# Expert down weights in three slots of whole rows instead of four slots of 256 columns

## The edit

The down matrix is cut by rows instead of by columns: three slots of 512 rows, each row whole (1024 floats, 4 KB), four rows on each partition, 2.1 MB a slot. The slots of an expert number 11 instead of 12; `e_ring` keeps its size. TensorE takes a down slot as 8 matmuls of 512 columns, four for each half of the output, and accumulates both halves over the three slots. So both halves are complete only after the last slot. ACT's copy of the first half now waits for a new semaphore, `y0_ps`, which TensorE raises after the first half's last matmul, and `scatter(0)` moves from behind down slot 2 to behind the last slot, just ahead of `scatter(1)`.

```diff
-E_COLS = 256
 GK = 2
-NS = 12
 EARLY = 4
+NGU = 8
+NS = NGU + FB
+DOWN_AT = (NGU - EARLY) * GK * E_FF
...
+    at = DOWN_AT + (i - NGU) * (P // CAP) * D
+    return m.e_ring[:, at:at + (P // CAP) * D].rearrange("p (j n) -> p j n", n=D)
...
     else:
-        src = I["w_e_down"][0, e, :, (i - 8) * E_COLS:(i - 7) * E_COLS]
-    sp.dma_start(expert_place(m, i), src.rearrange("(k p) n -> p k n", p=P)).then_inc(m.e_landed[i], 16)
+        src = I["w_e_down"][0, e, :, :].rearrange("(j b p) n -> b p j n", b=FB, p=P)[i - NGU]
+    sp.dma_start(expert_place(m, i), src).then_inc(m.e_landed[i], 16)
...
-                act.wait_ge(used, e * NS + 10)
+                act.wait_ge(y0_ps, e + 1)
                 act.activation(ysb[:, 0:BANK], ps[:, DOWN[0], :], ACT.Copy).then_inc(y_act, 1)
...
-                for i in range(4):
-                    pe.wait_ge(landed[8 + i], e * 16 + 16)
-                    for b in range(FB):
+                for b in range(FB):
+                    pe.wait_ge(landed[NGU + b], e * 16 + 16)
+                    for h in range(2):
                         for j in range(J):
-                            mm = pe.matmul(ps[j * CAP:(j + 1) * CAP, DOWN[i // 2], (i % 2) * NC:(i % 2 + 1) * NC],
-                                           hT[:, b, j * CAP:(j + 1) * CAP], place(8 + i)[:, j * FB + b, :],
-                                           start=b == 0, stop=b == FB - 1)
+                            mm = pe.matmul(ps[j * CAP:(j + 1) * CAP, DOWN[h], :], hT[:, b, j * CAP:(j + 1) * CAP],
+                                           place(NGU + b)[:, j, h * BANK:(h + 1) * BANK], start=b == 0, stop=b == FB - 1)
+                        if b == FB - 1 and h == 0:
+                            mm.then_inc(y0_ps, 1)
                     mm.then_inc(used, 1)
-                    if i == 2:
-                        pe.wait_ge(y_act, e + 1)
-                        scatter(0)
+                pe.wait_ge(y_act, e + 1)
+                scatter(0)
                 pe.wait_ge(y_dve, e + 1)
                 scatter(1)
```

More of the change, by code:

```diff
@@ L1116 @@
 FB = FJ // P
-E_COLS = 256
 GK = 2
-NS = 12
 EARLY = 4
+NGU = 8
+NS = NGU + FB
+DOWN_AT = (NGU - EARLY) * GK * E_FF
 def expert_place(m, i):
-    n = E_FF if i < 8 else E_COLS
-    ring = m.ring[:, i * GK * E_FF:(i + 1) * GK * E_FF] if i < EARLY else m.e_ring[:, i - EARLY, :]
-    return ring.rearrange("p (k n) -> p k n", n=n)
+    if i < EARLY:
+        return m.ring[:, i * GK * E_FF:(i + 1) * GK * E_FF].rearrange("p (k n) -> p k n", n=E_FF)
+    if i < NGU:
+        return m.e_ring[:, (i - EARLY) * GK * E_FF:(i - EARLY + 1) * GK * E_FF].rearrange("p (k n) -> p k n", n=E_FF)
+    at = DOWN_AT + (i - NGU) * (P // CAP) * D
+    return m.e_ring[:, at:at + (P // CAP) * D].rearrange("p (j n) -> p j n", n=D)
 def load_expert(sp, m, I, e, i):
-    if i < 8:
+    if i < NGU:
         w = I["w_e_gate"] if i < 4 else I["w_e_up"]
         r = (i % 4) * GK * P
-        src = w[0, e, r:r + GK * P, :]
+        src = w[0, e, r:r + GK * P, :].rearrange("(k p) n -> p k n", p=P)
     else:
-        src = I["w_e_down"][0, e, :, (i - 8) * E_COLS:(i - 7) * E_COLS]
-    sp.dma_start(expert_place(m, i), src.rearrange("(k p) n -> p k n", p=P)).then_inc(m.e_landed[i], 16)
+        src = I["w_e_down"][0, e, :, :].rearrange("(j b p) n -> b p j n", b=FB, p=P)[i - NGU]
+    sp.dma_start(expert_place(m, i), src).then_inc(m.e_landed[i], 16)
 def experts(nc, m, I, st):
@@ L1156, in experts @@
         J = P // CAP
-        NC = E_COLS
         ACC = (0, 1, 2, 3)
@@ L1162, in experts @@
         LOGIT, AFF, SLOT = 0, 6, 7
-        m.e_ring = sb("e_ring", [P, NS - EARLY, GK * E_FF])
+        m.e_ring = sb("e_ring", [P, DOWN_AT + FB * J * D])
         xgT = sb("xgT", [P, DC, N_EXP * CAP])
@@ L1198, in experts @@
                              "y_act", "y_dve", "scattered"))
+        y0_ps = sem("y0_ps")
         def place(i):
@@ L1299, in _ @@
                 pe.wait_ge(gs_ready, e + 1)
-                for i in range(8):
+                for i in range(NGU):
                     pe.wait_ge(landed[i], e * 16 + 16)
@@ L1386, in _ @@
                 dve.wait_ge(sg_ready, e + 1)
-                dve.wait_ge(used, e * NS + 8)
+                dve.wait_ge(used, e * NS + NGU)
                 dve.tensor_tensor(hs[:, :], ps[:, UP, 0:FJ], sg[:, :], ALU.mult).then_inc(h_ready, 1)
@@ L1390, in _ @@
                 dve.tensor_copy(hT[:, :, :].rearrange("p b c -> p (b c)"), ps[:, GATE, 0:FJ]).then_inc(hT_ready, 1)
-                dve.wait_ge(used, e * NS + 12)
+                dve.wait_ge(used, e * NS + NS)
                 dve.tensor_copy(ysb[:, BANK:], ps[:, DOWN[1], :]).then_inc(y_dve, 1)
@@ L1408, in _ @@
             with pool.Fori(0, N_EXP - 1) as e:
-                pool.wait_ge(used, e * NS + 8)
+                pool.wait_ge(used, e * NS + NGU)
                 take_hot(e + 1)
```

## The program it belongs to

```python
def _expert_choice_ffn(x, norm_g, w_router, w_e_gate, w_e_up, w_e_down):
    xn = _rmsnorm(x, norm_g)
    aff = jax.nn.softmax((xn @ w_router).astype(jnp.float32), axis=-1)
    cap = CAPACITY_FACTOR * S // N_EXPERTS
    gate, idx = lax.top_k(jnp.swapaxes(aff, 1, 2), cap)
    xg = xn[bidx, idx]
    h = (jax.nn.silu(jnp.einsum('becd,edf->becf', xg, w_e_gate))
         * jnp.einsum('becd,edf->becf', xg, w_e_up))
    yo = jnp.einsum('becf,efd->becd', h, w_e_down) * gate[..., None].astype(xg.dtype)
    return jnp.zeros((B, S, D), yo.dtype).at[bidx, idx].add(yo)
```

## The kernel as it stood

| | us |
|---|---|
| median of 3 runs | 1723.43 |
| lowest, highest | 1721.76, 1723.63 |
| profiled execution, first to last instruction | 1720.2 |
| expert transfers in it, first issue in the block to the last copy of the sums | 366.1 to 1133.7 |
| TensorE busy | 1319.8 (77%) |
| DVE busy | 548.6 (32%) |
| ACT busy | 512.4 (30%) |
| POOL busy | 363.1 (21%) |

### One profiled run, no edit

One profiled execution on the slowest core, in us unless ns is written; L12 is line 12 of the kernel. 1 busy time (PEld: TensorE's weight loads), 2 busy tenths in 40 slices (PEclk: granted clock), 3 DMA queues, 4 the chain that ended last, 5 costly groups with the idle time before them and its releaser, 6 DMA issues. The chain is left out here.

```text
span 1720.2 us, 19582 instructions
## 1 busy us (share of the span) xinstructions
PE 1319.8 (77%) x7848; PEld 864.2 (50%) x7848; DVE 548.6 (32%) x864; ACT 512.4 (30%) x733; POOL 363.1 (21%) x163
## 2 busy tenths in 40 slices
PE   7977788868566554555665555679999999999998
PEld 7855566654211111111221111257788877778886
DVE  3687875641000000000000000046333362653343
ACT  5534445322000000000000000044444355754342
POOL 0363444620000000000000000027322316222221
PEclk9987999899877889887778888899999999999999
DMA  6432233659999999999999999995565546345550
GB/s 222 154 129 75 74 98 120 224 227 387 388 388 388 388 389 393 397 397 396 389 388 388 388 389 391 397 324 171 170 196 180 186 154 196 123 139 185 189 183 25
DMA packets 226924, 446.75 MB, mean 260 GB/s; under 512 B 8376, under 2 KB 155192, under 8 KB 226880
## 3 DMA queue, kind: packets, MB, share of 16 engines
q1 hardware_dynamic: 225248, 445.29, 72.4%
q10 hardware_dynamic: 1632, 0.87, 0.2%
HBM read 445.09 MB, written 1.05 MB: 259 GB/s over the span
## 5 line engine op out<-in xcount | busy, mean ns | idle before, releaser
L1305 PE MATMUL ps<-sb_e_ring,sb_consts 128*32 128x384 f32 x1024 | 125.3, 621 | 102.4 <-DMA sb_e_ring<-w_e_up 102.4
L1317 PE MATMUL ps<-sb_e_ring,sb_hT 128*32 128x256 f32 x1536 | 121.6, 461 | 94.7 <-DMA sb_e_ring<-w_e_down 89.5
L162 PE MATMUL ps<-net_whi,sb_xhi 128*128 128x512 f32 x480 | 190.1, 396 | 4.3 <-DVE sb_xlo L235 3.3
L164 PE MATMUL ps<-net_whi,sb_xlo 128*128 128x512 f32 x480 | 187.2, 390 | 0.0
L163 PE MATMUL ps<-net_wlo,sb_xhi 128*128 128x512 f32 x480 | 186.9, 389 | 0.0
L150 POOL TENSOR_TENSOR mix_wlo<-sb_mix_ring,mix_whi 128x2048 fp32r<-128x2048 f32 (+2 forms) x33 | 145.6, 4415 | 148.0 <-ACT mix_whi L140 93.6
L1305 PE MATMUL ps<-sb_ring,sb_consts 128*32 128x384 f32 x1024 | 106.6, 543 | 77.4 <-DMA sb_ring<-w_e_gate 67.6
L1388 DVE TENSOR_TENSOR sb_sg<-ps,sb_sg 128x384 f32<-128x384 f32 x16 | 8.9, 558 | 447.0 <-PE ps L1305 447.0
L1403 POOL COPY sb_hotgs<-sb_xs 128x256 f32 (+1 forms) x16 | 6.4, 402 | 682.2 <-PE ps L1305 665.4
L1684 ACT ACTIVATE net_whi<-sb_ring 128x2048 fp32r<-128x2048 f32 x64 | 122.4, 1916 | 64.0 <-PE ps L164 61.7
L1697 POOL TENSOR_TENSOR net_wlo<-sb_ring,net_whi 128x2048 fp32r<-128x2048 f32 x20 | 92.2, 4612 | 215.4 <-ACT net_whi L1684 215.4
(11 more groups left out here) (334 smaller groups left out, 2108.9 us busy)
## 6 DMA issues: line engine op xcount, KB each, us to landing
sb_ring<-w_e_gate SPq DMA_DIRECT2D x64, 1536.0 KB, 14.0
sb_e_ring<-w_e_up SPq DMA_DIRECT2D x64, 1536.0 KB, 25.3
sb_e_ring<-w_e_down SPq DMA_DIRECT2D x64, 1536.0 KB, 18.2
sb_ring<-ffn_w_gu SPq DMA_DIRECT2D x88, 512.0 KB, 4.7
sb_mix_ring<-w_in SPq DMA_DIRECT2D x24, 1024.0 KB, 5.0
sb_ring<-ffn_w_down SPq DMA_DIRECT2D x22, 1024.0 KB, 5.0
sb_ring<-a_w_in SPq DMA_DIRECT2D x8, 1024.0 KB, 12.9
sb_ring<-kv_w SPq DMA_DIRECT2D x8, 1024.0 KB, 5.2
```

The lines of the kernel that those rows point to most:

```text
L162: pe.matmul(out, hi, whi, start=start, stop=False)
L164: return pe.matmul(out, lo, whi, start=False, stop=stop)
L1305: mm = pe.matmul(ps[j * CAP:(j + 1) * CAP, GATE if i < 4 else UP, 0:FJ], xgs[:, k, :], place(i)[:, q, j * FJ:(j + 1) * FJ], start=k == 0, ...
L1317: mm = pe.matmul(ps[j * CAP:(j + 1) * CAP, DOWN[i // 2], (i % 2) * NC:(i % 2 + 1) * NC], hT[:, b, j * CAP:(j + 1) * CAP], place(8 + i)[:, ...
```

## On the chip

Run time went down by 2.4%.

| | before | after |
|---|---|---|
| median of 4 runs each, us | 1722.6 | 1681.59 |
| lowest, highest, us | 1719.19, 1723.63 | 1678.66, 1684.09 |
| profiled execution, first to last instruction, us | 1720.2 | 1676.9 |
| DMA packets of the queue that loads the weights | 225,248 | 151,264 |

The changed kernel is faster: the ratio of its time to the time before is 0.9761 (95% interval 0.9743 to 0.9779), 41 us less. 1684 was forecast, within 1677 to 1693. (The median before has one run more than the table ahead of the prediction.)

The account below looks back on a forecast made before the run. The experts' stage was taken as bound by its weight transfers, the sum of their times. Profiled span 1720.2 - 41.6 (15 experts' savings) + 2.4 (last expert's end) = 1681.0; the median lies 3.2 higher: 1684 us, range 1677 to 1693.

Parts of the forecast that it names:

- The rates: Down transfers in the experts: 4 KB rows move at 411 GB/s instead of 348, 2.77 us less per expert.
- Rival (b): Down transfers: row spacing counts too, so only 387 GB/s is reached; 1698.5 us, chance 0.06.
- rival (c): Down transfers: run length does nothing, the rate stays at 348 GB/s; 1725.8 us, chance 0.04.
- (d): Down rate stays at 348 GB/s and the last expert's end runs at the low clock; 1728.3 us, chance 0.02.
- The number of experts: Experts' stage: 15 experts save 2.77 us each, 41.6 us in all; expert 0's saving is lost.
- Rival (a): Start of the experts: expert 0 saves too, 16 x 2.77 = 44.3 us; 1681.5 us, chance 0.08.
- Inner experts' matmuls and waits at nothing: TensorE and ACT in the inner experts: wider matmuls, moved scatter and new wait hide behind transfers, costing nothing.
- The end of the last expert: Last landing to next stage: uncovered, 1.2 us more at full clock, 2.4 forecast, at most 4.9.
- one block at the low clock: Last expert's end: one of three blocks runs at the low granted clock, adding another 1.2 us.

Follow-up runs that it names:

- e2: Changed kernel with each down slot loaded by four transfers of 128 whole rows each (4 KB runs); 1683.81 us, ratio 0.978 to the kernel before.
- e1: Changed kernel with each down slot loaded by four transfers of 256 columns each (1 KB runs); 1724.92 us, ratio 1.0016 to the kernel before.
- e3: Changed kernel, four transfers of 128 whole rows per down slot, each row laid down in SBUF in four separate 1 KB pieces; 1723.56 us, ratio 1.0009.
- e5: Changed kernel's transfers, but TensorE waits for all three down slots, then runs 48 matmuls of 256 columns; 1688.37 us, ratio 0.9799.
- e4: Changed kernel with each down slot loaded by two transfers of 512 columns (2 KB runs); 1694.05 us, ratio 0.9843 to the kernel before.
- e6: Changed kernel with a partition's four down rows per slot as one 16 KB run, TensorE reading operands with a step; 1671.64 us, ratio 0.9708.
- e7: e6 plus 12 KB runs for gate and up slots, tokens and gain laid out to match; 1665.68 us, ratio 0.9673 to the kernel before.
- e8: Changed kernel with each down slot loaded by eight transfers of 128 columns (512 B runs); 1780.94 us, ratio 1.0351 to the kernel before.

## Review

### Why the prediction was right, point by point

**The rates.** 411 GB/s was taken for whole rows; the changed kernel shows 408, and the control e2 410. The single `ffn_w_down` transfer was the right row to lean on: a short transfer's rate between its ends was that of the long stream. Rival (b), that four rows 1.5 MB apart would only reach 387, and rival (c), that length does nothing, both fall with the stretch at 408, and (d) falls with (c); e1 and e3 show that (c) is wrong because of the length and not because something else changed with it.

**The number of experts.** From the first issue for expert 1 to the last landing the kernel before took 1128.2 - 400.3 = 727.9 us and the changed one 1083.8 - 397.6 = 686.2: 41.8 us less, where 15 x 2.77 = 41.6 were forecast. Expert 0's own saving was lost as described: the DMA engines stand still from 395 to 398, while the earlier trace rows showed only a dip. From the block's first issue to expert 1's first 35.3 us passed, against 34.1 before, so nothing of that saving came through. Rival (a) falls, though its 1681.5 us are just what was measured: that agreement is luck, and what makes up the difference to 1684 stands below.

**Inner experts' matmuls and waits at nothing.** Right; e5 shows it more strongly, with 11 to 12.7 us of idling ahead of the down slots that cost the inner experts nothing.

**The end of the last expert.** 7.0 us at the full clock were worked out, 8.2 forecast, 6.6 measured in the profiled run. That is 0.8 more than before, where 2.4 were forecast and 1.2 was the least. At the full clock the term was sized 0.4 us too high: the two scatters run into each other (3.70 us, not 2 x 1.98), and the last slot's instructions take 1.9 us, not 2.0. The other 1.2 us were for one block at the low clock. In this run the low clock did not fall on the end but some 5 us after it, on matmuls of the next stage (granted clock 0.55 from 1095 to 1098); what it cost there is not shown. The traces of the other runs with this order of scatters show how it varies: the end took 6.6 us in e4, 8.1 to 8.3 in e2, e3, e6 and e7, and 9.3 in e1 and e8. So 8.2 was the commonest case, room above it was rightly kept, and the changed kernel's profiled run had good luck.

**What the sum did not have.** Of the 43.3 us between the two profiled spans, 3.8 come from ahead of the experts: the block's first issue is at 362.4 instead of 366.1, in code that did not change. The granted clock of the stretch from 300 to 340 us was 0.96 there and 0.87 before. Of the others, the routing ran 1.1 us longer (from the block's first issue to expert 1's), the transfers 41.8 shorter, the end 0.8 longer, and the rest of the program 0.4 longer: 3.8 - 1.1 + 41.8 - 0.8 - 0.4 = 43.3. The early start goes with no kernel: of the ten traces three begin the block at 362.3 to 362.7 us with a clock of 0.96 in that stretch (the changed kernel, e4 and e6), and seven at 366.1 to 367.4 with 0.87 or 0.88; e2 and e5, with the changed kernel's code ahead of the block, are among the seven. What decides it is open. The four runs of the changed kernel lie 5 us apart, in two pairs, and the profiled one is of the faster pair; the slower pair (1683.93 and 1684.09) is where the forecast stood. That the pairs differ by this start is likely, but only one of the four has a trace.

### What to carry to other kernels

Where a stage is bound by its transfers, look at the rate of each kind of transfer in a stretch of its own, and lay out the work so that each contiguous piece is as long as it can be: here each piece cost about 9.5 ns of one of 16 DMA engines on top of 37.5 ns per KB, so against pieces of 16 KB, 1 KB pieces give away nearly a fifth of the rate and 4 KB pieces some 4%. The contraction order of a matmul is free, so rows that follow each other in HBM can be dealt to the same partition; pay for it with strides in operands on an engine that waits anyway. Then cost the two ends separately: what the first unit saves can be lost to the work that releases it, and what is moved behind the last landing is paid in full.

### What the runs showed of the hardware

- One straight line, fitted to the rates of 1, 2, 4 and 6 KB of the kernel before (348, 387, 411 and 418 GB/s), gave the rates of pieces that the fit had not seen: 290, 427 and 430 GB/s for 0.5, 12 and 16 KB, against 290, 425 and 429 to 431 measured. New streams of 1, 2 and 4 KB moved at 349, 387 and 408 to 410. That pieces as long as 6 KB still left 2 to 3% was not expected.
- Pieces are counted where either side breaks: rows read without a gap in HBM but laid down in 1 KB pieces move at 349 GB/s, as 1 KB runs do (e3), and the queue counts 227,296 packets in either case (e1, e3).
- A float32 moving operand with a step of 16 bytes doubled TensorE's time for the same columns: 11.05 us instead of 5.37 for 64 instructions at the full clock (e6).
- The same step went with a higher granted clock. From 430 to 1040 us it was 0.96 in e6, with TensorE busy for 479 of the 610 us, and 0.80 in the changed kernel, busy for 376. A stepped slot at the full clock (2.9 us) takes about as long as one without the step at the low clock (2.79 us, as often in the changed kernel's last expert).
